# State products of 257 columns in a bank per half, and gate projections in two PSUM banks instead of three

## The diff under test

The state product of a half has 257 columns and a bank of its own (banks 0 to 3, `2 * d + jj`), and the products for n alone are gone. The outputs move to banks 4 and 5. The projections alternate between banks 6 and 7. The modulation block goes to bank 5 in slot 0 and to bank 3 in slot 1. VectorE updates the state in two operations of 257 columns for each direction; at the end of a prompt sequence a small copy takes n from the state. Cut to its core:

```diff
-    FILL, fb, na = [], 0, 0
+    FILL, na = [], 0
...
-        fb += 1
-        one = dict(gi=gi, job=h * 7 + 3 + f, first=(jj == 0 and tb == 0), jj=jj, tb=tb, bank=5 + fb % 3, which=which,
+        one = dict(gi=gi, job=h * 7 + 3 + f, first=(jj == 0 and tb == 0), jj=jj, tb=tb, bank=6 + gi % 2, which=which,
...
         if (gi + 1) * 64 // 160 > gi * 64 // 160:
-            fb += 1
-            one["ada"] = (na, 32 + na, 5 + fb % 3)
+            one["ada"] = (na, 32 + na)
...
...
-        def fill(one):
+        def fill(one, slot):
...
             if one["ada"]:
-                a, blk, b = one["ada"]
+                a, blk = one["ada"]
+                b = (5, 3)[slot]
                 claim(b)
...
                 for d, i, sq in chains(n):
-                    claim(d)
                     hold.wait_ge(*S.of(("vp", h, n, d)))
...
                     for jj in range(2):
-                        mm = pe.matmul(PS[d][:, jj * 256:(jj + 1) * 256], lhsT=kh[:, i, jj * 128:(jj + 1) * 128],
-                                       rhs=vp[d][:, 0:256], start=True, stop=True)
+                        claim(2 * d + jj)
+                        mm = pe.matmul(PS[2 * d + jj][:, 0:257], lhsT=kh[:, i, jj * 128:(jj + 1) * 128], rhs=vp[d][:],
+                                       start=True, stop=True)
+                        taken[2 * d + jj] = (V, ("cst", h, n, d))
                     mm.then_inc(*P.up(("st", h, n, d)))
-                    taken[d] = (V, ("cst", h, n, d))
-                claim(4)
+                for one in fills(h, n, 0):
+                    fill(one, 0)
                 for d, i, sq in chains(n):
-                    for jj in range(2):
-                        mm = pe.matmul(PS[4][:, d * 2 + jj:d * 2 + jj + 1], lhsT=kh[:, i, jj * 128:(jj + 1) * 128],
-                                       rhs=vp[d][:, 256:257], start=True, stop=True)
-                mm.then_inc(*P.up(("stn", h, n)))
-                taken[4] = (V, ("cst", h, n, 1))
-                for one in fills(h, n, 0):
-                    fill(one)
-                for d, i, sq in chains(n):
-                    claim(2 + d)
+                    claim(4 + d)
                     hold.wait_ge(*V.of(("pt", h, 4)))
-                    pe.matmul(PS[2 + d][:, 0:257], lhsT=PT[:, d, i, :], rhs=vp[d][:], start=True, stop=False)
+                    pe.matmul(PS[4 + d][:, 0:257], lhsT=PT[:, d, i, :], rhs=vp[d][:], start=True, stop=False)
...
                 for one in fills(h, n, 1):
-                    fill(one)
+                    fill(one, 1)
...
                     hold.wait_ge(*S.of(("cb", h, n, d)))
-                    dve.scalar_tensor_tensor(out=Cst[sq][d][:, :, 0:256], in0=Cst[sq][d][:, :, 0:256],
-                                             scalar=WI[:, col, i:i + 1],
-                                             in1=PS[d][:, :].rearrange("p (a b) -> p a b", a=2), op0=ALU.mult,
-                                             op1=ALU.add).then_inc(*V.up())
-                    hold.wait_ge(*P.of(("stn", h, n)))
                     last = PAIRS[n][0] >= 1 and PAIRS[n][1] == 1
-                    n_out = ncol[:, PAIRS[n][0] - 1, d, h, :] if last else Cst[sq][d][:, :, 256]
-                    dve.scalar_tensor_tensor(out=n_out, in0=Cst[sq][d][:, :, 256],
-                                             scalar=WI[:, col, i:i + 1], in1=PS[4][:, d * 2:d * 2 + 2], op0=ALU.mult,
-                                             op1=ALU.add).then_inc(*V.up(("cst", h, n, d)))
+                    for jj in range(2):
+                        dve.scalar_tensor_tensor(out=Cst[sq][d][:, jj, :], in0=Cst[sq][d][:, jj, :],
+                                                 scalar=WI[:, col, i:i + 1], in1=PS[2 * d + jj][:, 0:257], op0=ALU.mult,
+                                                 op1=ALU.add).then_inc(*(V.up() if last else V.up(("cst", h, n, d))))
+                    if last:
+                        hold.wait_ge(*V.now())
+                        dve.tensor_copy(out=ncol[:, PAIRS[n][0] - 1, d, h, :], in_=Cst[sq][d][:, :, 256]).then_inc(
+                            *V.up(("cst", h, n, d)))
```

More of the change, by code:

```diff
@@ L909, in fill @@
                 for k in range(16):
-                    mm = pe.matmul(PS[b][:, 0:2], lhsT=wad_b[:, k, :], rhs=condB[:, :, k], start=(k == 0), stop=(k == 15))
+                    mm = pe.matmul(PS[b][:, 0:2], lhsT=wad_b[:, k, :], rhs=condB[:, :, k], start=(k == 0),
+                                   stop=(k == 15))
                 mm.then_inc(*P.up(("adac", a)))
@@ L915, in pe_heads @@
             if what == "fill":
-                fill(FILL[k])
+                fill(FILL[k], 0)
             else:
@@ L969, in pe_heads @@
                     for jj in range(2):
-                        mm = pe.matmul(PS[d][:, jj * 256:(jj + 1) * 256], lhsT=kh[:, i, jj * 128:(jj + 1) * 128],
-                                       rhs=vp[d][:, 0:256], start=True, stop=True)
+                        claim(2 * d + jj)
+                        mm = pe.matmul(PS[2 * d + jj][:, 0:257], lhsT=kh[:, i, jj * 128:(jj + 1) * 128], rhs=vp[d][:],
+                                       start=True, stop=True)
+                        taken[2 * d + jj] = (V, ("cst", h, n, d))
                     mm.then_inc(*P.up(("st", h, n, d)))
-                    taken[d] = (V, ("cst", h, n, d))
-                claim(4)
+                for one in fills(h, n, 0):
+                    fill(one, 0)
                 for d, i, sq in chains(n):
-                    for jj in range(2):
-                        mm = pe.matmul(PS[4][:, d * 2 + jj:d * 2 + jj + 1], lhsT=kh[:, i, jj * 128:(jj + 1) * 128],
-                                       rhs=vp[d][:, 256:257], start=True, stop=True)
-                mm.then_inc(*P.up(("stn", h, n)))
-                taken[4] = (V, ("cst", h, n, 1))
-                for one in fills(h, n, 0):
-                    fill(one)
-                for d, i, sq in chains(n):
-                    claim(2 + d)
+                    claim(4 + d)
                     hold.wait_ge(*V.of(("pt", h, 4)))
-                    pe.matmul(PS[2 + d][:, 0:257], lhsT=PT[:, d, i, :], rhs=vp[d][:], start=True, stop=False)
+                    pe.matmul(PS[4 + d][:, 0:257], lhsT=PT[:, d, i, :], rhs=vp[d][:], start=True, stop=False)
                     hold.wait_ge(*S.of(("cb", h, n, d)))
                     for jj in range(2):
-                        mm = pe.matmul(PS[2 + d][:, 0:257], lhsT=qT[:, jj, i * 128:(i + 1) * 128],
+                        mm = pe.matmul(PS[4 + d][:, 0:257], lhsT=qT[:, jj, i * 128:(i + 1) * 128],
                                        rhs=Cbf[sq][d][:, jj, :], start=False, stop=(jj == 1))
                     mm.then_inc(*P.up(("num", h, n, d)))
-                    taken[2 + d] = (S if first_visit(n, d, i) else V, ("hs", h, n, d))
+                    taken[4 + d] = (S if first_visit(n, d, i) else V, ("hs", h, n, d))
                 for one in fills(h, n, 1):
-                    fill(one)
+                    fill(one, 1)
         claim(4)
@@ L1210, in act_heads @@
                             hold.wait_ge(*S.of(("hn", h - 1, NT - 1)))
-                        act.mul(out=HS[:, i, :], in_=PS[2 + d][:, 0:256], mul=dnr[d][:, 1:2]).then_inc(*S.up(("hs", h, n, d)))
+                        act.mul(out=HS[:, i, :], in_=PS[4 + d][:, 0:256], mul=dnr[d][:, 1:2]).then_inc(*S.up(("hs", h, n, d)))
             hold.wait_ge(*V.of(("eps", h)))
@@ L1305, in end_step, with fill @@
                                 in_=PSB[4][:, 0:256].rearrange("p (a b) -> p a b", a=2)).then_inc(*V.up(("hmT", h, i)))
-        def fill(one):
+        def fill(one, slot):
             if one["ada"]:
-                a, blk, b = one["ada"]
+                a, blk = one["ada"]
                 hold.wait_ge(*P.of(("adac", a)))
-                dve.tensor_scalar(out=modT[:, blk, :], in0=PS[b][:, 0:2], scalar1=badaT[:, blk:blk + 1], scalar2=None,
+                dve.tensor_scalar(out=modT[:, blk, :], in0=PS[(5, 3)[slot]][:, 0:2], scalar1=badaT[:, blk:blk + 1], scalar2=None,
                                   op0=ALU.add).then_inc(*V.up(("adac", a)))
@@ L1344, in dve_heads @@
                     hold.wait_ge(*S.of(("cb", h, n, d)))
-                    dve.scalar_tensor_tensor(out=Cst[sq][d][:, :, 0:256], in0=Cst[sq][d][:, :, 0:256],
-                                             scalar=WI[:, col, i:i + 1],
-                                             in1=PS[d][:, :].rearrange("p (a b) -> p a b", a=2), op0=ALU.mult,
-                                             op1=ALU.add).then_inc(*V.up())
-                    hold.wait_ge(*P.of(("stn", h, n)))
-                    last = PAIRS[n][0] >= 1 and PAIRS[n][1] == 1
-                    n_out = ncol[:, PAIRS[n][0] - 1, d, h, :] if last else Cst[sq][d][:, :, 256]
-                    dve.scalar_tensor_tensor(out=n_out, in0=Cst[sq][d][:, :, 256],
```

(13 more changed lines are left out.)

## What the kernel has to compute

```python
def step(carry, xs):                       # one chunk of one direction
    ...
    num = jnp.einsum("bhts,bhsv->bhtv", s, vc) + wi[..., None] * jnp.einsum("bhtd,bhdv->bhtv", qc, C)
    den = jnp.sum(s, -1) + wi * jnp.einsum("bhtd,bhd->bht", qc, n)
    h = num / jnp.maximum(jnp.abs(den), jnp.exp(-m_t))[..., None]
    ...
    C_new = decay[..., None, None] * C + jnp.einsum("bhs,bhsd,bhsv->bhdv", wk, kc, vc)
    n_new = decay[..., None] * n + jnp.einsum("bhs,bhsd->bhd", wk, kc)
...
mod = jax.nn.silu(cond) @ w_ada + b_ada    # modulation, 96 blocks of 128 columns here
h = _layernorm(x) * (1.0 + sc1) + sh1
p = h @ w_in                               # q, k, v, o, scan gates, fr, ga, gb
mixed = jax.nn.sigmoid(ga) * (hm @ w_br_m) + jax.nn.sigmoid(gb) * (fr @ w_br_f)
```

## Where the time went without the edit

| | |
|---|---|
| Time, median of 3 executions | 4678.96 us (4675.62 to 5228.75) |
| The profiled execution | 4681.15 us, span 4679.6 us on the slowest core |
| TensorE busy | 4441.2 us (95%), granted clock 0.987 on that core |
| VectorE, ScalarE busy | 2155.0 us (46%), 1236.0 us (26%) |
| Chain that ended last | TensorE 84%, DMA 7%, VectorE 4% |
| State products, line 970, 256 columns | 320, median 272 ns |
| The products for n, line 977, 1 column | 320, median 163 ns |
| Output products, line 986, 257 columns | mean 272 ns |
| State update on VectorE, lines 1345 and 1352 | 744 ns (512 columns), 212 ns (2 columns) |
| Update of HS on VectorE, line 1372 | 468 ns (256 columns) |

### Its profile

How to read it: one execution, slowest core, us unless ns; L and a number is a source line. 1 busy time by engine, 2 the same in 40 slices (tenths; PEclk the granted TensorE clock), 3 DMA queues, 4 the chain that set the end, 5 groups by cost and what they waited for, 6 DMA issues and landing times.

```text
span 4679.6 us, 65705 instructions; the slowest of 8 cores (4658.0 to 4679.6 us)
## 1 busy us (share of the span) xinstructions
PE 4441.2 (95%) x24717; PEld 2230.3 (48%) x24717; DVE 2155.0 (46%) x4342; ACT 1236.0 (26%) x2058; POOL 355.5 (8%) x348
## 2 busy tenths in 40 slices
PE   3689999999999999999899999999999998999998
PEld 2354565565665554444444444444444443444443
DVE  2443424234224244568765555555555552222544
ACT  1334324233233210037643223232232220000000
POOL 2100000000000000035310000000000000000000
PEclk9999999999999999999999999999999999999999
DMA  9535425335245227766553233233233326337552
GB/s 192 125 84 107 82 45 109 67 66 116 48 85 99 68 84 181 192 169 202 168 124 63 61 69 71 59 62 77 53 62 77 80 62 212 146 137 260 199 189 106
DMA packets 266648, 521.42 MB, mean 111 GB/s; under 512 B 67440, under 2 KB 192800, under 8 KB 242368
## 3 DMA queue, kind: packets, MB, share of 16 engines
q0 software_dynamic: 43536, 195.12, 23.0%
q1 hardware_dynamic: 207392, 270.46, 18.4%
q10 hardware_dynamic: 15408, 51.65, 3.0%
HBM read 566.96 MB, written 147.37 MB: 153 GB/s over the span
## 4 chain that ended last, share of the span: by engine, by line
PE 84%; DMA 7%; DVE 4%; issue 2%; ACT 2%; POOL 1%; SPq 0%; DVEq 0%; ACTq 0%; POOLq 0%
PE ps L1975 32%; PE ps L2287 16%; PE ps L901 12%; PE ps L929 4%; PE ps L1729 4%; PE ps L1014 3%; PE ps L880 3%; PE ps L957 2%; PE ps L808 2%; DMA mixT_d<-mxs 2%; DMA adab<-w_ada 1%; DMA prow<-posrow 1%; DMA bgate<-b_gate 1%; PE ps L1946 1%; PE ps L970 1%
## 5 line engine op out<-in xcount | busy, mean ns | idle before, releaser
L1975 PE MATMUL ps<-h2T,wu 128*128 128x512 bf16 x7040 | 1521.6, 379 | 0.0
L1975 PEld LDWEIGHTS ps<-h2T,wu 128*128 128x128 bf16 x7040 | 689.2, 98 | 831.4 <-issue 2.3
L2287 PE MATMUL ps<-wd,zb 128*128 128x512 bf16 x3520 | 763.3, 380 | 19.4 <-DMA zb<-z_d 15.7
L2138 ACT ACTIVATE cbuf<-ps,cvT 128x512 f32<-128x512 f32 x440 | 341.5, 778 | 977.1 <-PE ps L1975 977.1
L901 PE MATMUL ps<-hT,wbuf 128*128 128x512 bf16 x2560 | 585.2, 382 | 0.0
L2287 PEld LDWEIGHTS ps<-wd,zb 128*128 128x128 bf16 x3520 | 344.9, 98 | 437.8 <-issue 24.9
L2168 DVE SCALAR_TENSOR_TENSOR cbuf<-ps,cvT,cbuf 128x511 f32<-128x511 f32 x352 | 263.6, 749 | 451.8 <-ACT cbuf L2138 451.5
L901 PEld LDWEIGHTS ps<-hT,wbuf 128*128 128x128 bf16 x2560 | 246.1, 98 | 273.4 <-issue 10.2
L1946 PE MATMUL ps<-wout,mxt 128*128 128x512 bf16 x1280 | 283.2, 383 | 0.0
L2171 DVE SCALAR_TENSOR_TENSOR cbuf<-ps,cvT,cbuf 128x511 f32<-128x511 f32 x352 | 263.9, 750 | 38.4 <-DVE cbuf L2168 2.3
L2318 DVE TENSOR_TENSOR y2tmp<-ps,g2bc 128x512 f32<-128x512 f32 x80 | 51.5, 685 | 494.8 <-PE ps L2287 435.5
(11 more groups left out here) (262 smaller groups left out, 4040.5 us busy)
## 6 DMA issues: line engine op xcount, KB each, us to landing
zb<-z_d SPq DMA_DIRECT2D x80, 704.0 KB, 6.7
wu<-w_up POOLq DMA_DIRECT2D x44, 1024.0 KB, 8.0
xt<-xs SPq DMA_DIRECT2D x32, 1024.0 KB, 7.1
wbuf<-w_in POOLq DMA_DIRECT2D x32, 1024.0 KB, 13.2
wad<-w_ada POOLq DMA_DIRECT2D x64, 512.0 KB, 6.9
z_d<-zs SPq DMA_DIRECT2D x44, 640.0 KB, 3.3
wdb_d<-w_down POOLq DMA_DIRECT2D x44, 512.0 KB, 11.5
sg_d<-sgs SPq DMA_DIRECT2D x160, 128.0 KB, 2.8
```

The source lines that it names most:

```text
L1975: mm = pe.matmul(PS[b][:, :], lhsT=wus[n % NWU][:, k, (j % 2) * 128:(j % 2 + 1) * 128], rhs=h2T[tb][:, k, :], start=(k == 0), stop=(k == K ...
L2138: act.activation(out=cb[:, part, tb * 512:(tb + 1) * 512], in_=PS[UB[s]][:, :], func=AF.Identity, bias=cvT[:, 3, blk:blk + 1], scale=cvT[: ...
L2287: mm = pe.matmul(PS[bk][:, :], lhsT=zb[u % 2][jp][:, jl, ti * 128:(ti + 1) * 128], rhs=wd[jp][:, jl, qq * 512:(qq + 1) * 512], start=(jg = ...
```

## Timing with the edit

The edit hardly moved the run time (+0.25%).

The changed kernel is slower by a quarter of a per cent: ratio to the kernel before 1.0025, 95% interval 1.0014 to 1.0036, which is 11.7 us (6.6 to 16.8) of 4679.69 us. Medians of ten executions: 4691.92 us against 4679.69 us; some executions, of every kernel here, ran at a lower clock, and the ratios leave those out.

A forecast was written before the change was run, and what follows sets the result against it. The prediction took TensorE to bound the kernel where the change acts. It summed 4679 - 8 (removed products) + 12 to 17 (new waits) = 4683 to 4688 us and said 4684, range 4671 to 4694 us.

The forecast's parts named there:

- the four one-column products of a step: In each scan step, removed: they hold TensorE for 0.10 us, not 163 ns each; 80 steps make 8 us.
- the 257th column: In the state products: adds nothing visible, as 256 and 257 columns both take about 272 ns.
- the fourth product behind a block waits: In the scans, TensorE waits for VectorE's read of bank 5 or 3: 0.28 or 0.19 us each, 12 to 17 us.
- the higher price: Behind each modulation column: 0.28 us lost, as TensorE goes on 0.14 us after VectorE's end.
- 61 of the 64 blocks lie in the scans: Modulation columns: 61 of 64 lie in the scans, which gives 12 to 17 us of added waiting.
- two banks for the projections cost nothing: Gate projections: ScalarE has emptied a bank by 1025.47, and TensorE wants it back some 3.6 us later.
- the state update costs VectorE about the same: Per direction in the scans: 744 and 212 ns before, two operations like the 468 ns one after.
- only TensorE's own time and its new waits count: In the scans: gate projections follow with hardly a gap, and VectorE is idle for several us a step.
- a sum of 4683 to 4688 us: Whole kernel: 4679 less 8 us for removed products plus 12 to 17 us for waits; 4684 was named.
- the low end: Whole kernel: 4683 us, the lower end of the sum, with 12 us of added waits.
- the half-priced wait: Behind each modulation column: 0.19 us lost if VectorE frees the bank when its next operation begins.

## Afterwards

### Why the prediction was right in kind and short in size

The main cause: behind nearly every modulation block TensorE waits for VectorE to read it, because the block lies in a bank that TensorE's fourth product behind it takes again. That is 0.28 to 0.29 us for each of 58 blocks, 16.5 us, against 8.4 us that the removed products for n gave back. The difference, 8.1 us, agrees with what the scans lost: 7.5 us (651.1 to 658.6 us from the first state product to the last output product of a head, summed over the four heads, mean of the eight cores). Added to the old kernel alone, with the bank wanted one product earlier in slot 1, the wait lengthened the scans by 21.2 us and the kernel by a factor of 1.0039. With the blocks moved so that nobody waits for them, the new kernel came to 0.9981 of the old.

The second cause, 4.2 us: the outputs now use the two banks that the transposes behind the last scan write, so these wait for VectorE, 2.7 us on every core, and the projection behind them runs in part at half the clock, 1.5 us in the mean. Together: 16.5 - 8.4 + 4.2 = 12.3 us, against 11.7 us measured. This second wait is read from the traces of both kernels; no run takes it away alone.

- Predicted: the four one-column products of a step hold TensorE for 0.10 us, 8 us in all, not 163 ns each. Right. Leaving them out of the old kernel shortened its scans by 8.4 us; 320 times 163 ns would have been 52 us. The Trainium skill, "TensorE: Matmul & The Clock Gate", section "Back-to-back issue gap", puts an issue floor of about 25 ns under small matmuls. The traces agree: the four took 0.10 us, and the 16 two-column products of a block 0.43 us (1021.75 to 1022.17), 26 to 27 ns each.
- Predicted: the 257th column adds nothing visible. Right: four products of 257 columns take 0.43 us from start to start, as four of 256 did.
- Predicted: the fourth product behind a block waits, 0.19 or 0.28 us. The mechanism was right, and the higher price was the true one. VectorE's next operation started at 1022.56 and its read ended at 1022.64; TensorE went on at 1022.79, 0.15 us behind the end of the read. The bank is free when the read has ended, not when the next operation begins.
- Predicted: 61 of the 64 blocks lie in the scans. They do, but 58 of them cost a wait: 30 in slot 0 and 28 in slot 1. The other three stand behind the last step of a head and have no state product behind them.
- Predicted: two banks for the projections cost nothing. Right: the old kernel with that alone had a ratio of 0.9996 and scans of 651.8 us, within 0.7 us.
- Predicted: the state update costs VectorE about the same. Right: the four operations from 1022.56 let the next one start at 1024.13, 1.57 us later. The two pairs of the kernel before took the same 1.57 us in one step of its trace (1016.83 to 1018.40).
- Predicted: only TensorE's own time and its new waits count, and the new waits are those behind the blocks. This is the step that was off: the list was short by one. It looked for the next user of banks 3 and 5 behind a block, and not for the users that the outputs meet in their new banks, 4 and 5. The transposes behind the last scan are such users, and this wait was put at nothing. It cost 4.2 us with the clock behind it.
- Predicted: a sum of 4683 to 4688 us, and from it 4684. The forecast of 5 us more lies below the measured growth of 11.7 us (6.6 to 16.8). Of the missing 7 us, the wait behind the transposes is 4.2, and some 3 come from taking the number near the low end, where the half-priced wait stood: 16.5 and 8.4 us alone would have given 4687. That 4691.92 us still lay in the range of 4671 to 4694 is owed to the width of the range and not to a term of the sum.

What stays open: the interval of the measured growth is 10 us wide, so the agreement of 12.3 with 11.7 us is no proof of the sum; its terms rest on the traces.

Putting the block beside the outputs in bank 5, in columns that they leave free, is no way out. The Trainium skill, "PSUM — Partial Sum Buffer", section "PSUM bank collisions raise a hardware error", has PSUM guarded by the bank (and quadrant) and not by the address, so TensorE would have to wait for the read there too. No run here tried to share a bank in that way.

### What to carry to other kernels

Where all eight banks are spoken for, ask of every short-lived result which product wants its bank next and how many matmuls lie between: here TensorE's last start on the block is followed by some 0.5 us until the read has ended and 0.15 us until the next matmul, so anything that wants the bank within 0.6 us stalls. Follow every result that moves to another bank to all later users of that bank, those behind the loop included: the outputs' move cost 2.7 us of waiting in one place behind the last scan. Choose the bank whose next user is furthest away, or move the short product ahead of a long one; six products between (0.66 us) were enough. Price a removed matmul by the distance of the starts and not by the length of its record, and look for new stalls there too, since the view of waits did not list one of the 16.5 us behind the blocks.

### What the runs showed of the hardware that was not expected

The first projection of a scan runs in part at half the clock, in both kernels: of the 32 (four heads on eight cores) 31 took longer than at the full clock in the kernel before and 26 in the kernel after. The windows view of the kernel after, core 1, the first projection of the third head and a stretch of the second (PE, PEld, DVE, ACT, POOL busy, granted clock, DMA share, GB/s):

```profile
1008.60:1013.50 4.90, 4.90 (x17) 1.86 (x15) 1.66 (x4) 0.86 (x2) 0.00 (x0) 0.65 1.00 154
1014.50:1017.50 3.00, 3.00 (x16) 1.35 (x15) 0.72 (x5) 2.17 (x5) 0.00 (x0) 1.00 0.99 195
```

A granted clock of 0.65 over the first stretch is a mixture of the two levels: its matmuls start 0.43 us apart for most of it (1.2 GHz) and 0.22 us at the end (2.4 GHz). Ahead of it TensorE had stood still, 2.18 us and 1.08 us, with two transposes between. The timeline:

```profile
1006.63 0.27 PE L887 MATMUL ps<-ident,hg 128*128 128x128 bf16 x2 [2.18 <-DVE hg L1288]
...
1007.98 0.78 PE L970 MATMUL ps<-Vp,kh 128*128 128x257 bf16 x4 [1.08 <-ACT Vp L1150]
...
1008.60 5.30 PE L899 MATMUL ps<-hT,wbuf 128*128 128x512 bf16 x16
```

The projection then took 5.14 us to the outputs and not 3.45, so a wait at the start of a scan can cost more than its own length: 1.7 us here, and 1.3 us in the same head on the profiled core of the kernel before.
